# Seven half-size products per pair of blocks for the last six blocks of the second branch's projection

### Which function is being tuned?

```python
y_a = o_a.reshape(B, S, GLA_HEADS * GLA_DV) @ w_gla_out          # first branch
y_b = o_b.reshape(B, S, MLA_HEADS * MLA_V) @ w_mla_out           # second branch
g = jax.nn.sigmoid(gates.astype(jnp.float32)).astype(x.dtype)
merged = g[..., :D] * y_a + g[..., D:] * y_b
x = x + merged @ w_o
...
x = x + expert_choice_ffn(x, ...)                                # 16 experts, most of the time
```

### Which lines change?

The second branch's first two blocks stay whole; its last six become three pairs of seven half-size products, with the scheme of the gate blocks (`gate_products`, now with `o_operand`). The sums of rows of the second branch's input are made on VectorE from rows loaded again (`load_o`, `o_sums_of`), rounded on ScalarE (`o_sums_high`, `o_last_high`) and given their low parts on VectorE (`o_sums_low`, `o_last_low`). They lie in memory which holds the first branch's operand until that branch's last block is done (`d_used` at `Y0 + KD`). `y_sum` puts the products together, `y_gate` applies the gate by quarters. The output projection starts with the PSUM banks in the order in which they come free. Cut to its core (`w_slot`, `w_sum` and `w_whole` only take other buffers for these pairs):

```diff
-OUT0 = Y0 + 2 * KD
+Y_WHOLE = KD + 2
+Y_PAIRS = 3
+OUT0 = Y0 + Y_WHOLE
...
-                hT_parts = sb_in(late_mem, "hT_parts", [P, KD, 2, S], F32R)
+                parts_mem = ExitStack()
+                with parts_mem:
+                    hT_parts = sb_in(parts_mem, "hT_parts", [P, KD, 2, S], F32R)
+                last_mem = ExitStack()
+                with last_mem:
+                    o_sums = sb_in(last_mem, "o_sums", [P, 3, KD // 2, 2, HALF], F32R)
+                    pair_raw_mem = ExitStack()
+                    with pair_raw_mem:
+                        o_raw_odd = sb_in(pair_raw_mem, "o_raw_odd", [P, 2, S])
+                    y_hi = sb_in(last_mem, "y_hi", [P, 3, HALF], F32R)
+                    third_mem = ExitStack()
+                    with third_mem:
+                        sb_in(third_mem, "below_o_third", [P, 2, HALF])
+                        o_third = sb_in(third_mem, "o_third", [P, HALF])
+                    y_lo = sb_in(last_mem, "y_lo", [P, 3, HALF], F32R)
+                    y_tmp = sb_in(last_mem, "y_tmp", [P, 2, HALF])
...
+        def o_whole(n, k):
+
+            if n == 3:
+                return (o_third[:], y_tmp[:, 0, :], y_tmp[:, 1, :], y_c[:])[k]
+            return (stage, o_raw_odd)[k % 2][:, n // 2, n % 2 * HALF:n % 2 * HALF + HALF]
+
+        def o_last(k):
+            return (stage, o_raw_odd)[k % 2][:, 1, HALF:S]
+
+        def o_split(n, k):
+            if n == 3:
+                return oT_hi[:, k, HALF:S], oT_lo[:, k, HALF:S]
+            return o_sums[:, n, k, 0, :], o_sums[:, n, k, 1, :]
+
+        def o_operand(j, k):
+            if j in (0, 1, 4):
+                rows, toks = (0 if j == 0 else KD // 2) + k, slice(HALF, S) if j == 4 else slice(0, HALF)
+                return oT_hi[:, rows, toks], oT_lo[:, rows, toks]
+            return o_split({2: 0, 3: 3, 5: 2, 6: 1}[j], k)
...
+            def load_o(k):
+                if k == 0:
+                    sp.wait_ge(oT_lo_ok, 2 * KD)
+                elif k == 1:
+                    sp.wait_ge(d_used, Y0 + KD)
+                else:
+                    sp.wait_ge(o_lo_ok.sem, o_lo_ok.at(3 * (k - 1)))
+                for j in range(2):
+                    sp.dma_start((stage, o_raw_odd)[k % 2][:, j, :], ob_dram[KD // 2 * j + k]).then_inc(o_in[k].sem, 16)
...
-            for m in range(2 * KD):
-                if m + 2 < 2 * KD:
-                    load_job((m + 2) // KD, 1, (m + 2) % KD, Y0 + m + 2)
-                    load_gate(m + 2)
-                if 2 <= m + 2 < KD:
+            for m in range(KD):
+                load_job((m + 2) // KD, 1, (m + 2) % KD, Y0 + m + 2)
+                if m == KD - 1:
+                    load_o(0)
+                load_gate(m + 2)
+                if m + 2 < KD:
                     load_stage(m + 2)
+            load_o(1)
+            load_pair(PAIRS)
+            load_o(2)
+            load_o(3)
+            load_gate(KD + 2)
+            load_gate(KD + 3)
+            load_pair(PAIRS + 1)
+            load_gate(KD + 4)
+            load_gate(KD + 5)
+            load_pair(PAIRS + 2)
+            load_gate(KD + 6)
+            sp.wait_ge(s_lo_ok.sem, s_lo_ok.at(PRODUCTS * (PAIRS + Y_PAIRS) - 1))
+            sp.wait_ge(s_sum.sem, s_sum.at(4 * (PAIRS + Y_PAIRS)))
             load_out(0)
             load_out(1)
+            load_gate(KD + 7)
...
+                    if p == PAIRS:
+                        pe.wait_ge(y_ev, KD + (1 if j < 2 else 2))
+                        if j in (2, 3):
+                            pe.wait_ge(o_lo_ok.sem, o_lo_ok.at(12 if j == 2 else 16))
...
+            for m in range(Y_WHOLE):
                 branch_job(m)
-
-            pe.wait_ge(y_ev, 2 * KD - 2)
-            halves_first = [(half, j) for half in range(2) for j in range(4)]
+            for p in range(PAIRS, PAIRS + Y_PAIRS):
+                gate_products(p)
+
+            free_first = {(1, 1): 0, (1, 2): 0, (1, 3): 1, (0, 1): 2, (0, 2): 4, (1, 0): 5, (0, 0): 6, (0, 3): 7}
...
+            def o_sums_of(k):
+                dve.wait_ge(o_in[k].sem, o_in[k].at(32))
+                b11, b12, b21, b22 = o_whole(0, k), o_whole(1, k), o_whole(2, k), o_last(k)
+                dve.tensor_tensor(b11, b12, b11, ALU.subtract).then_inc(o_sum.sem, 1)
+                dve.wait_ge(o_sum.sem, o_sum.at(4 * k + 1))
+                dve.tensor_tensor(b12, b22, b12, ALU.subtract).then_inc(o_sum.sem, 1)
+                dve.tensor_tensor(o_whole(3, k), b22, b11, ALU.subtract).then_inc(o_sum.sem, 1)
+                dve.wait_ge(o_sum.sem, o_sum.at(4 * k + 3))
+                dve.tensor_tensor(b21, b21, o_whole(3, k), ALU.subtract).then_inc(o_sum.sem, 1)
+
+            def o_sums_low(k):
+                for n in range(3):
+                    dve.wait_ge(o_hi_ok.sem, o_hi_ok.at(3 * k + n + 1))
+                    hi, lo = o_split(n, k)
+                    low_part(lo, o_whole(n, k), hi).then_inc(o_lo_ok.sem, 1)
+
+            def o_last_low(k):
+                dve.wait_ge(o_hi_ok.sem, o_hi_ok.at(12 + k + 1))
+                hi, lo = o_split(3, k)
+                low_part(lo, o_whole(3, k), hi).then_inc(o_lo_ok.sem, 1)
...
+            def y_sum(p, n):
+
+                q = p - PAIRS
+                dve.wait_ge(prod_mm.sem, prod_mm.at(PRODUCTS * p + (2, 4, 4, 5, 7, 7, 7)[n]))
+                if n == 0:
+                    dve.wait_ge(p1_ok.sem, p1_ok.at(p + 1))
+                dve.wait_ge(u_ok.sem, u_ok.at(SUMS * p + (0, 0, 2, 3, 3, 5, 5)[n]))
+                if n == 1 and q == 0:
+                    dve.wait_ge(o_lo_ok.sem, o_lo_ok.at(15))
+                if n == 0 and q == 0:
+                    dve.wait_ge(o_lo_ok.sem, o_lo_ok.at(16))
+                if n in (0, 3, 5) and (q or n):
+                    dve.wait_ge(y_ev, Y_WHOLE + 4 * q + {0: -1, 3: 1, 5: 2}[n])
+                u0, u1 = y_tmp[:, 0, :], y_tmp[:, 1, :]
+                dst = (y_c[:], u1, u0, y_c[:], u1, y_c[:], u0)[n]
+                add = (u0, u0, u1, u0, u1, u1, u1)[n]
+                j = (1, 3, 2, 4, 6, 2, 5)[n]
+                dve.tensor_tensor(dst, ps[:, product_bank(p, j), :], add, ALU.add).then_inc(u_ok.sem, 1)
+
+            def y_gate(p, n):
+
+                q, i = p - PAIRS, 2 + 2 * (p - PAIRS) + n // 2
+                slot = i % 2
+                gate = sg[:, slot, 0:HALF] if n in (0, 3) else sg[:, slot, HALF:S]
+                dve.wait_ge(sg_in[slot].sem, sg_in[slot].at(16 * ((KD + i) // 2) + 16))
+                dve.wait_ge(u_ok.sem, u_ok.at(SUMS * p + (1, 4, 6, 7)[n]))
+                dve.tensor_tensor(gate, y_tmp[:, 0, :] if n == 3 else y_c[:], gate, ALU.mult).then_inc(y_ev, 1)
+                if n % 2:
+                    dve.wait_ge(y_ev, Y_WHOLE + 4 * q + n + 1)
+                    dve.tensor_tensor(mT[:, i, :], mT[:, i, :], sg[:, slot, :], ALU.add).then_inc(m_ok, 1)
...
+            p = PAIRS
+            o_sums_of(0)
+            o_sums_low(0)
+            o_sums_of(1)
+            o_sums_low(1)
+            o_sums_of(2)
+            o_sums_low(2)
+            product(KD)
+            weights_low(p, (0, 1))
+            weight_sums(p, range(4))
+            o_sums_of(3)
+            o_sums_low(3)
+            weights_low(p, (2, 3))
+            for k in range(4):
+                o_last_low(k)
+            weights_low(p, (4,))
+            product(KD + 1)
+            weights_low(p, (5, 6))
+            for p in range(PAIRS, PAIRS + Y_PAIRS - 1):
+                y_sum(p, 0)
+                y_gate(p, 0)
+                weight_sums(p + 1, range(4))
+                weights_low(p + 1, (0, 1))
+                y_sum(p, 1)
+                y_sum(p, 2)
+                weights_low(p + 1, (2, 3))
+                y_sum(p, 3)
+                y_gate(p, 1)
+                weights_low(p + 1, (4, 5))
+                y_sum(p, 4)
+                y_sum(p, 5)
+                y_sum(p, 6)
+                y_gate(p, 2)
+                y_gate(p, 3)
+                weights_low(p + 1, (6,))
+            p = PAIRS + 2
+            y_sum(p, 0)
+            y_gate(p, 0)
+            dense_lo(OUT0)
+            y_sum(p, 1)
+            y_sum(p, 2)
+            merged_lo(0)
+            y_sum(p, 3)
+            y_gate(p, 1)
+            merged_lo(1)
+            y_sum(p, 4)
+            y_sum(p, 5)
+            y_sum(p, 6)
+            dense_lo(OUT0 + 1)
+            y_gate(p, 2)
+            y_gate(p, 3)
+            for k in range(2, KD):
+                out_lo(k)
+                merged_lo(k)
...
+                    if p == PAIRS and j in (2, 3, 4):
+                        act.wait_ge(o_lo_ok.sem, o_lo_ok.at(12))
+                    elif p == PAIRS:
+                        act.wait_ge(d_used, OUT0 - (j < 2))
...
+            def o_sums_high(k):
+                for n in range(3):
+                    act.wait_ge(o_sum.sem, o_sum.at(4 * k + (1, 2, 4)[n]))
+                    act.wait_ge(d_used, Y0 + KD)
+                    hi, _ = o_split(n, k)
```

(166 more changed lines are left out.)

### Where does the old version spend its time?

One profiled execution on the slowest core, in us unless ns is written; L12 is line 12 of the kernel. 1 busy time (PEld: TensorE's weight loads), 2 busy tenths in 40 slices (PEclk: granted clock), 3 DMA queues, 4 the chain that ended last, 5 costly groups with the idle time before them and its releaser, 6 DMA issues.

```text
span 1966.6 us, 26535 instructions
## 1 busy us (share of the span) xinstructions
PE 1894.1 (96%) x9316; PEld 1599.0 (81%) x9316; DVE 1340.5 (68%) x1800; ACT 1027.5 (52%) x1682; POOL 136.7 (7%) x139
## 2 busy tenths in 40 slices
PE   7999999999999999999999999996699999999998
PEld 7988888888878888888888888885588888888886
DVE  4477776777864656566866334435799898898986
ACT  6475555555563424344534112222477777877775
POOL 1111110011000000000000000000010100101010
PEclk9999999999999999999999999998799999999999
DMA  6100000000311112021353533524899999999993
GB/s 206 43 24 11 23 17 23 19 22 12 118 55 44 55 33 65 21 71 61 123 175 132 178 123 92 182 119 162 335 362 401 393 400 400 388 400 390 400 392 80
DMA packets 146136, 322.04 MB, mean 164 GB/s; under 512 B 17921, under 2 KB 72577, under 8 KB 146049
## 3 DMA queue, kind: packets, MB, share of 16 engines
q1 hardware_dynamic: 141296, 304.09, 41.7%
q0 software_dynamic: 4752, 16.78, 3.4%
HBM read 283.07 MB, written 37.75 MB: 163 GB/s over the span
## 4 chain that ended last, share of the span: by engine, by line
PE 88%; DVE 7%; ACT 2%; issue 1%; DMA 1%; POOL 1%; SPq 0%; ACTq 0%; DVEq 0%; POOLq 0%
PE ps L969 23%; PE ps L971 23%; PE ps L970 23%; PE ps L958 7%; PE ps L1046 5%; PE ps L1255 1%; PE ps L1267 1%; PE ps L1086 1%; PE ps L1085 1%; DVE pT_lo L1523 1%; PE ps L1239 1%; PE ps L1399 1%; PE ps L1265 1%; DVE top_i L2215 1%; DVE qR L1704 1%
## 5 line engine op out<-in xcount | busy, mean ns | idle before, releaser
L1523 DVE TENSOR_TENSOR w_lo<-w_raw,w_hi 128x1024 fp32r<-128x1024 f32 x384 | 442.6, 1218 | 54.9 <-ACT w_hi L2734 54.7
L2734 ACT ACTIVATE w_hi<-w_raw 128x1024 fp32r<-128x1024 f32 x384 | 370.8, 1053 | 12.8 <-DMA w_raw<-in_w_gate_e 12.4
L969 PE MATMUL ps<-w_hi,xeT_hi 128*128 128x512 f32 x512 | 201.3, 393 | 1.8 <-DVE xeT_lo L1523 1.0
L971 PE MATMUL ps<-w_hi,xeT_lo 128*128 128x512 f32 x512 | 199.7, 390 | 0.0
L970 PE MATMUL ps<-w_lo,xeT_hi 128*128 128x512 f32 x512 | 199.2, 389 | 0.0
L1523 DVE TENSOR_TENSOR d_lo<-d_raw,d_hi 128x1024 fp32r<-128x1024 f32 (+1 forms) x64 | 68.1, 1072 | 168.3 <-ACT d_hi L2451 163.6
L1753 DVE TENSOR_REDUCE row_max<-ps 128x1 f32<-128x1024 f32 x64 | 78.3, 1223 | 104.6 <-PE ps L1086 104.6
L2451 ACT ACTIVATE d_hi<-d_raw 128x1024 fp32r<-128x1024 f32 x46 | 48.8, 1061 | 190.6 <-PE ps L971 130.8
L969 PE MATMUL ps<-hT_parts,d_hi 128*128 128x512 f32 x368 | 144.8, 393 | 0.8 <-DVE obS L1776 0.8
L971 PE MATMUL ps<-hT_parts,d_lo 128*128 128x512 f32 x368 | 143.4, 390 | 0.0
L970 PE MATMUL ps<-hT_parts,d_hi 128*128 128x512 f32 x368 | 143.3, 389 | 0.0
(11 more groups left out here) (372 smaller groups left out, 4208.1 us busy)
## 6 DMA issues: line engine op xcount, KB each, us to landing
w_raw<-in_w_gate_e SPq DMA_DIRECT2D x128, 512.0 KB, 7.1
w_raw<-in_w_up_e SPq DMA_DIRECT2D x128, 512.0 KB, 6.8
w_raw<-in_w_down_e SPq DMA_DIRECT2D x128, 512.0 KB, 5.9
d_raw<-in_w_in SPq DMA_DIRECT2D x80, 256.0 KB, 3.2
gates_T<-stage SPq DMA_DIRECT2D x16, 512.0 KB, 2.9
sg<-gates_T SPq DMA_DIRECT2D x16, 512.0 KB, 3.6
xs<-in_x SPq DMA_DIRECT2D x8, 512.0 KB, 12.5
rows_T<-hT SPq DMA_DIRECT2D x2, 2048.0 KB, 6.9
```

The costliest lines, as they stand in the source:

```text
L969: pe.matmul(out_ap, a_hi, b_hi, start=start, stop=False)
L971: return pe.matmul(out_ap, a_lo, b_hi, start=False, stop=stop)
L1523: return dve.tensor_tensor(dst, whole, high.bitcast(F32), ALU.subtract)
L2734: nc.scalar.activation(w_hi[:, n % RING, :], w_raw[:, n % RAW, :], ACT.Copy).then_inc(hi_ok, 1)
```

### How fast was the old version?

| what | value |
|---|---|
| median of the runs | 1968.76 us |
| profiled execution, its own time | 1968.3 us |
| its span | 1966.6 us |
| mean granted TensorE clock | 0.987 |
| TensorE busy, of the span | 1894.1 us (96%) |
| VectorE busy, of the span | 1340.5 us (68%) |
| TensorE share of the chain that ended last | 88% |
| TensorE busy in each 20 us window from 920 to 1300 us | 20.00 us |
| VectorE busy in 1160:1180 / 1180:1200 | 5.95 / 9.44 us |

### Faster or slower?

The kernel needs nearly the same time, 0.4% more.

The changed kernel takes 1975.98 us (median of seven runs, 1973.53 to 1978.6); the kernel before, with the runs made beside it, 1967.71 us (1966.89 to 1969.85). The ratio is 1.004, 95% interval 1.003 to 1.0051: slower by 8.3 us, between 5.9 and 10.0 us. The profiled execution took 1973.53 us with a span of 1971.8 us, 5.2 us over the span of before; it is the fastest of the seven.

The account below looks back on a forecast made before the run. TensorE was taken to bound the stretch where the change acts; 8.2 us saved on matmuls, 11 us of pause and 2 us of lower clock summed to +5 us, 1973.5 us, range 1968.5 to 1978.

Parts of the forecast that it names:

- Matmuls: Second branch on TensorE: 84 matmuls in place of 96 per pair of blocks, 36 fewer at 0.2265 us, worth 8.2 us.
- The list: VectorE's serial work after the first branch's last gate multiplication, 1165.0 us to near 1199 us, including 2 us for hand-overs.
- The pause: TensorE runs dry near 1188 us, waiting 11 us ahead of the first pair's third product.
- The clock: After the pause TensorE restarts at the lower clock level (0.50) for some 4 us, losing about 2 us more.
- What came after: Later pairs find VectorE far enough ahead, and the output projection's start is covered.
- The sum: Whole kernel: -8.2 + 11 + 2 = +5 us, giving 1973.5 us.
- The way to the other side: If hand-overs overlap and VectorE's list is 6 us shorter: pause of 5 us without a lower clock, 1965.5 us.

### Why was the prediction right?

**Main cause.** TensorE ran dry at the head of the second branch, since the row sums put a list of 35 us on VectorE, held up by the reload of the rows, ahead of an operation for which the third half-size product waits. The two pauses measured 2.8 and 8.6 us and the lower clock after them 2.1 us, against 8.2 us for the matmuls that fell away. With the list shortened (28 of the 32 operations for the row sums cut to 32 of 512 columns, which leaves out most of the sums), the rows loaded earlier and the awaited multiplication earlier, the pauses were gone and the kernel took 1960.74 us, 15.2 us under the changed one.

**Matmuls.** Forecast: 36 fewer at 0.2265 us, -8.2 us. The profiles count 9316 matmuls before and 9280 after. With no pause left the kernel was 7.0 us under the kernel before, interval 4.9 to 10.0, and from the second branch's first matmul to the output projection's last its profile was 8.0 us shorter. Right.

**The list.** Forecast: it starts at 1165.0 us and ends near 1199 us, 34 us, with 2 us of it for hand-overs. Measured 1163.0 to 1198.25 us, 35.2 us. Two errors cancelled: the hand-overs took 5.4 us, mostly since the second pair of reloaded rows was issued at 1163.4 us, only after the first branch's last gate multiplication had ended, and VectorE could go on with it at 1170.1 us, while the operations took 29.8 us in place of 31.8. VectorE's 512-column operations last 0.68 us, but those that need no result of the one ahead started every 0.60 us, those that do every 0.72 us.

**The pause.** Forecast: one of 11 us, ahead of the third product. Measured: two, 2.8 us ahead of the first product (it waits for its weights' low part, which stands in the same list behind three rounds of sums) and 8.6 us ahead of the third. The sum, 11.4 us, was right, its place only in part.

**The clock.** Forecast: 2 us. The granted clock went from 1.00 to 0.50 (1.2 GHz) in the long pause, and ten matmuls then took 4.39 us in place of 2.27: 2.1 us. Right for this pause. With transposes put into it the matmuls behind it ran at the full pace, but began later by as much, so that run does not show the worth in the time.

**What came after.** Forecast: the later pairs and the output projection never wait. Measured: one wait of 0.3 us, ahead of the third pair. So this was nearly right, but with little to spare: with the multiplication earlier, the rows earlier, or both, that wait for the third pair's weights was 1.5 to 1.7 us. With the list shortened as well there was none. It went with how late these weights were issued beside TensorE: 24.3 us behind the start of the third half-size product in the changed kernel, 25.8 with both moves, 21.3 with the list shortened as well.

**The sum.** -8.2 + 11.4 + 2.1 + 0.3 = +5.6 us, and the profiled spans differ by 5.2 us. Part of that closeness is luck: from the second branch's first matmul to the output projection's last the changed kernel's profile is 6.8 us longer, and its second branch happened to begin 1.3 us earlier. The medians differ by 8.3 us, beyond the forecast's 5. The profiled execution is the fastest of seven. In two profiles of kernels that do the same up to there, the one with the awaited multiplication earlier and the one with transposes in the pause, the weights of the second whole block landed later beside TensorE (VectorE's list began 5.0 and 5.5 us behind the second branch's first matmul, in place of 3.7), the first pause was 4.1 and 5.0 us, and the clock fell after it too (0.77 and 0.78 in the window from 1185 to 1190 us). That would explain the median, and the mean granted clock fits it: 0.986 in the profiled execution, 0.984 to 0.985 in the other six. No profile of a slower execution of the changed kernel itself shows it, so it stays argued.

**The way to the other side** was a list 6 us shorter, which was to leave a pause of 5 us without a lower clock and 1965.5 us. Earlier rows and the earlier multiplication left a pause of 5.0 us, but the granted clock fell after it all the same (0.71 in the window from 1195 to 1200 us), and 1.1 and 1.7 us of other waits stood beside it. The time was 1969.67 us, level with the kernel before within its interval (0.9999 to 1.0018), not under it.

The Trainium skill's page "VectorE: DVE Perf Modes" (section on the TRN2 errata) gives a float32 two-tensor operation as (N + 151) / 0.96 ns, an estimate of 691 ns for 512 columns and 191 ns for 32. By that page the duration of one operation holds here: 682 to 694 ns, and 0.18 to 0.20 us with 32 columns.

### What carries over to other kernels?

Fewer matmuls pay only if the engine that prepares their operands has the time in that very stretch: write down its serial list from the moment its buffers come free to the entry that TensorE awaits, and set it against the matmuls that run meanwhile. Where such a list is fed by reloads through two buffers, each hides part of what the other costs: leaving out most of the sums alone gained 3.9 us, moving the loads and one entry 6.3 us, and both together 15.2 us. Look also at where in the list the awaited entry stands, since moving one line was worth 3.2 us.

### What did the runs show of the hardware?

A pause of TensorE of 2.8 us left the granted clock at 1.00 in one profile, as did pauses of 1.1 to 2.0 us in others. Pauses of 4.1, 5.0, 5.4, 8.1 and 8.6 us in several profiles were followed by matmuls at half the pace, and so was one of 3.4 us, which began some 3 us after matmuls that had still run at that pace. At the lower level 128x512 float32r matmuls start every 0.427 us, at the higher every 0.2265 us.

The Trainium skill's page "TensorE: Matmul & The Clock Gate" (Part 1, the subsection on 56 ns) states start-to-start times for N = 512 of 426.7 ns cold and 215.7 ns warm. The trace agrees with the first; the second differs from the 226.5 ns measured here with new weights for each matmul, and the measurement decides.
